# An expert stage written out without loops: eight buffers for each table, another order of groups, first weights fetched later

### Which function is being tuned?

```python
T, K = 512, 16                         # tokens, picks of a head; 8 heads
q = (ht @ w_q).reshape(T, 8, 2, 128)
s = einsum('thpc,hpnc->thpn', q, sub_keys)
...                                    # idx: best 16 of the sums of the best 16 of each half
a = einsum('td,tkd->tk', ht, u[idx])   # for each head
y += einsum('tk,tkd->td', softmax(best) * gelu_tanh(a), v[idx])
```

### What does the change do?

It rewrites the expert stage on four engines.

- Every hardware loop of the stage becomes straight code with constant waits. The copies of the indices (`UI`, `VI`), of the scores (`WS`) and of the activations (`HC`), and the products with `ZERO`, are gone: the gathers read `IDX`, the best-of-128 steps work in `Y` itself, and the dots read `H`.
- `u` has eight buffers, all of `G`. `v` has eight: four in `XT`, two in `SIG`, two in `H`. The dot's product goes back into its own `u` buffer. Diagonals have eight buffers. `AA` keeps eight groups.
- Groups come in another order: first heads 0 and 1 of all four blocks, then the other six heads of block 0, of block 1, and so on. The four blocks accumulate in eight banks.
- `v` runs behind `u`: `v_issued(u)` gives how many gathers of `v` stand ahead of gather `u`, none for the first 48 and then slightly over one for each, up to 480 of 512. Weights of group n are begun after dot `weighed_at(n)` and finished five dots later. The first gather of `v` waits until the wq stage has left its banks, since `XT` and `SIG` are read there.

```diff
-RING = 4
+PICKS = GROUPS * PEER_K
+U_RING = 8
+V_RING = 8
+DIAG_RING = 8
+V_BEHIND = 48
+A_RING = 8
...
+def group(n):
+
+    if n < 2 * NB:
+        return n // 2, n % 2
+    return (n - 2 * NB) // 6, 2 + (n - 2 * NB) % 6
...
+def v_issued(u):
+
+    return max(0, (u - V_BEHIND) * (PICKS - 32) // (PICKS - V_BEHIND))
+
+
+def weighed_at(n):
+
+    return max(36 + 6 * n, PEER_K * (n + 1))
...
+        UB = [G[:, k * D:(k + 1) * D] for k in range(U_RING)]
+        VB = ([XTF[:, k * D:(k + 1) * D] for k in range(4)] + [SIGF[:, k * D:(k + 1) * D] for k in range(2)]
+              + [H[:, 10 * T:12 * T], H[:, 16 * T:18 * T]])
...
+            for v in range(PICKS):
+                n, k = v // PEER_K, v % PEER_K
+                b = group(n)[0]
+                pe.wait_ge(diag_full, v + 1)
+                pe.wait_ge(v_loaded[v % V_RING], 16 * (v // V_RING + 1))
+                for half in range(2):
+                    mm = pe.matmul(ps[2 * b + half][:, :], DG[v % DIAG_RING],
...
+            def diagonal(v):
+
+                n = v // PEER_K
+                if v % PEER_K == 0:
+                    act.wait_ge(weights, n + 1)
+                if v >= DIAG_RING:
+                    act.wait_ge(v_done, v - DIAG_RING + 1)
+                act.activation(DG[v % DIAG_RING], ident, ACT.Copy, scale=GW[:, v:v + 1]).then_inc(diag_full, 1)
...
+            for u in range(PICKS + PEER_K):
+                if u in weighing:
+                    weigh(weighing[u])
+                for v in range(v_issued(u), v_issued(u + 1)):
+                    diagonal(v)
...
-            def gather(table, buf, index, loaded, k):
-                pool.indirect_dma_start(buf[k % RING], None, table,
-                                        bass.IndirectOffsetOnAxis(ap=index[:, k:k + 1], axis=0)
-                                        ).then_inc(loaded[k % RING], 16)
...
-                for k in range(PEER_K):
-                    if not last:
-                        hold(pool, "pool", dots, g * 16 + 16 + k + 13)
-                        gather(peer_u, UB, UI[(s + 1) % 2], u_loaded, k)
-                    hold(pool, "pool", v_done, g * 16 + k + 14)
-                    gather(peer_v, VB, VI[s], v_loaded, k)
...
+            def gather_u(u):
+
+                if u % PEER_K == 0:
+                    pool.wait_ge(picked, u // PEER_K + 1)
+                if u >= U_RING:
+                    pool.wait_ge(dots, u - U_RING + 1)
...
+            def gather_v(v):
+
+                if v == 0:
+                    pool.wait_ge(bank_free, POS["wq"] + 32 + 4)
+                if v >= V_RING:
+                    pool.wait_ge(v_done, v - V_RING + 1)
...
+            for u in range(PICKS):
+                for v in range(v_issued(u), v_issued(u + 1)):
+                    gather_v(v)
+                gather_u(u)
+            for v in range(v_issued(PICKS), PICKS):
+                gather_v(v)
...
-                    ch.link(dve.tensor_copy(WS, Y[:, ds(g * 256, 256)]))
+                    dve.wait_ge(sk_ready, h // 2 + 1)
...
+                if u in weighing:
+                    activated(weighing[u])
+                dve.wait_ge(u_loaded[u % U_RING], 16 * (u // U_RING + 1))
+                rows_u = UB[u % U_RING]
+                dve.tensor_tensor_reduce(out=rows_u, in0=rows_u, in1=tm(H, 0, D, group(n)[0]), scale=1.0,
+                                         scalar=0.0, op0=ALU.mult, op1=ALU.add,
+                                         accum_out=AA[n % A_RING][:, k:k + 1]).then_inc(dots, 1)
+                if n + 2 < GROUPS:
+                    route_step(n + 2, k)
+                if u - 4 in weighing:
+                    weighted(weighing[u - 4])
```

More of the change, by code:

```diff
@@ L87 @@
 _number(CC, [("ident", P), ("dist", 896), ("adm", P), ("slope", HEADS_B), ("cos", 128), ("sin", 128), ("iota", 16)])
+def group(n):
+    if n < 2 * NB:
+        return n // 2, n % 2
+    return (n - 2 * NB) // 6, 2 + (n - 2 * NB) % 6
+FIRST = {b: min(n for n in range(GROUPS) if group(n)[0] == b) for b in range(NB)}
+LAST = {b: max(n for n in range(GROUPS) if group(n)[0] == b) for b in range(NB)}
+def v_issued(u):
+    return max(0, (u - V_BEHIND) * (PICKS - 32) // (PICKS - V_BEHIND))
+def weighed_at(n):
+    return max(36 + 6 * n, PEER_K * (n + 1))
 def program(nc, x, xT, mem, wstream, fmvec, rows, norm_rows, consts, levels, subkeys, pT, peer_u, peer_v, out):
@@ L301, in program @@
         picked = sem("picked")
-        staged = sem("staged")
-        u_loaded = [sem(f"u_loaded{k}") for k in range(RING)]
-        v_loaded = [sem(f"v_loaded{k}") for k in range(RING)]
+        u_loaded = [sem(f"u_loaded{k}") for k in range(U_RING)]
+        v_loaded = [sem(f"v_loaded{k}") for k in range(V_RING)]
         sk_ready = sem("sk_ready")
@@ L774, in _ @@
                         mm.then_inc(bank_full, 1)
-            pe.wait_ge(zero_ready, 1)
             pe.wait_ge(bank_free, POS["wq"] + 32 + 4)
[L778 to L784, removed]
-                        for k in range(PEER_K):
[L786 to L793, removed]
+            for v in range(PICKS):
[5 more added lines that the diff above has]
+                    mm = pe.matmul(ps[2 * b + half][:, :], DG[v % DIAG_RING],
+                                   VB[v % V_RING][:, half * T:(half + 1) * T],
+                                   start=(n == FIRST[b] and k == 0), stop=(n == LAST[b] and k == PEER_K - 1),
                                    skip_group_check=True)
-                mm.then_inc(acc_full, 1)
-            pe.wait_ge(acc_free, 1 + NB)
+                mm.then_inc(v_done, 1)
+            pe.wait_ge(acc_free, NB)
             pe.wait_ge(loaded_p, 16)
@@ L1112, in _, with weigh @@
                     act.sem_inc(sk_ready, 1)
[L1114 to L1131, removed]
+            def weigh(n):
+                act.wait_ge(tanh_in, n + 1)
+                act.activation(EXPS, GW[:, n * 16:(n + 1) * 16], ACT.Exp, accum_out=SUMS)
+                act.activation(TH, GT, ACT.Tanh, scale=GELU_C).then_inc(tanh_out, 1)
@@ new lines, in diagonal @@
+            def diagonal(v):
[5 more added lines that the diff above has]
+                act.activation(DG[v % DIAG_RING], ident, ACT.Copy, scale=GW[:, v:v + 1]).then_inc(diag_full, 1)
+                if v % PEER_K == PEER_K - 1 and n == LAST[group(n)[0]]:
+                    b = group(n)[0]
+                    act.wait_ge(v_done, v + 1)
+                    act.activation(Y[:, b * D:b * D + T], ps[2 * b][:, :], ACT.Copy)
+                    act.activation(Y[:, b * D + T:(b + 1) * D], ps[2 * b + 1][:, :], ACT.Copy).then_inc(acc_free, 1)
@@ L1133, in projections @@
+            weighing = {weighed_at(n): n for n in range(GROUPS)}
+            for u in range(PICKS + PEER_K):
[3 more added lines that the diff above has]
+                    diagonal(v)
+            for v in range(v_issued(PICKS + PEER_K), PICKS):
+                diagonal(v)
             def projections(blocks):
@@ L1257, in pair @@
-            def pair(g, s, last):
-                if not last:
[L1260 to L1267, removed]
-                        hold(pool, "pool", dots, g * 16 + 16 + k + 13)
-                        gather(peer_u, UB, UI[(s + 1) % 2], u_loaded, k)
-                    hold(pool, "pool", v_done, g * 16 + k + 14)
-                    gather(peer_v, VB, VI[s], v_loaded, k)
@@ L1273, in _ @@
[L1273 to L1277, removed]
+            def gather_u(u):
[3 more added lines that the diff above has]
+                    pool.wait_ge(dots, u - U_RING + 1)
+                pool.indirect_dma_start(UB[u % U_RING], None, peer_u,
+                                        bass.IndirectOffsetOnAxis(ap=IDX[:, u:u + 1], axis=0)
+                                        ).then_inc(u_loaded[u % U_RING], 16)
@@ L1751, in route_step, with activated @@
                 if k == 15:
[L1752 to L1777, removed]
+                    ch.link(dve.tensor_scalar(GW[:, n * 16:(n + 1) * 16], BEST, BEST[:, 0:1], None, ALU.subtract))
+                    dve.tensor_copy(IDX[:, n * 16:(n + 1) * 16], PICK[:, 0:16]).then_inc(picked, 1)
+                    dve.wait_ge(picked, n + 1)
+            def activated(n):
+                a = AA[n % A_RING]
+                dve.wait_ge(dots, (n + 1) * PEER_K)
                 ch.link(dve.tensor_tensor(GT, a, a, ALU.mult))
@@ L1787, in _ @@
-            WEIGH_LINKS = 4
-            def two_groups(i, ahead):
-                if ahead:
-                    hold(dve, "dve", sk_ready, i + 2)
-                ch.link(dve.tensor_copy(HC, H[:, ds((i // (PEER_HEADS // 2)) * D, D)]))
-                for s in range(2):
-                    weigh(i * 2 + s, s, ahead)
-            dve.sem_inc(dots, 16)
-            def route(g):
-                for k in range(PEER_K):
-                    route_step(g, k)
-            ch.loop(2, ROUTE_LINKS, route)
@@ L1805, in _ @@
-            ch.loop(GROUPS // 2 - 1, 1 + 2 * (ROUTE_LINKS + WEIGH_LINKS), lambda i: two_groups(i, True))
```

(11 more changed lines are left out.)

46 lines of the change are left out of this document (17 added, 29 removed).

### What does the profiler show before the change?

The page is one execution under the profiler, slowest core; times in us unless marked ns, Lnnn a source line. Parts: engine busy times, 40 slices in busy tenths (PEclk is TensorE's granted clock), DMA queues, the critical chain, the costliest instruction groups (busy, mean ns, idle before and its releaser), DMA issues.

```text
span 3692.9 us, 36368 instructions
## 1 busy us (share of the span) xinstructions
PE 2985.0 (81%) x7956; PEld 1384.7 (37%) x7956; DVE 1816.9 (49%) x4167; ACT 719.1 (19%) x1605; POOL 1391.4 (38%) x1231
## 2 busy tenths in 40 slices
PE   8999779999669898788899867777777677677678
PEld 5444434454454444555444322222222222222224
DVE  0699322070451321388423466666666666666541
ACT  1110311021330112444311111111111111111111
POOL 0550000000110000033200477777777777777770
PEclk9999989999779999899999999899999989999999
DMA  5122011111001111001023799999999999999991
GB/s 205 68 79 80 27 53 68 68 69 68 1 0 57 72 69 71 0 24 46 31 83 114 268 346 347 340 344 349 351 352 349 338 344 348 352 339 352 355 335 58
DMA packets 159782, 666.78 MB, mean 181 GB/s; under 512 B 17568, under 2 KB 17952, under 8 KB 152480
## 3 DMA queue, kind: packets, MB, share of 16 engines
q0 software_dynamic: 147456, 536.94, 39.6%
q1 hardware_dynamic: 10768, 123.72, 9.0%
q10 hardware_dynamic: 1424, 4.75, 0.4%
HBM read 663.24 MB, written 2.10 MB: 180 GB/s over the span
## 4 chain that ended last, share of the span: by engine, by line
PE 36%; issue 34%; DMA 13%; DVE 8%; POOL 4%; ACT 4%; DVEq 1%; POOLq 0%; ACTq 0%
PE ps L401 10%; DMA G<-peer_u,H 9%; PE ps L629 6%; DMA G<-peer_v,H 5%; PE ps L789 4%; PE ps L666 3%; POOL G L1245 3%; PE ps L506 2%; PE ps L484 2%; PE ps L687 2%; PE ps L747 2%; DVE H L1771 1%; PE ps L475 1%; POOL H L1157 1%; PE ps L426 1%
## 5 line engine op out<-in xcount | busy, mean ns | idle before, releaser
L789 PE MATMUL ps<-G,H 128*128 128x512 f32 x2048 | 1073.4, 655 | 436.0 <-DMA G<-peer_v,H 262.7
L789 PEld LDWEIGHTS ps<-G,H 128*128 128x128 f32 x2048 | 376.1, 202 | 1133.3 <-issue 615.4
L401 PE MATMUL ps<-XT,W 128*128 128x512 f32 x1728 | 748.3, 594 | 11.4 <-issue 7.8
L1245 POOL DMA_INDIRECT G<-peer_u,H x512 | 554.3, 1083 | 289.8 <-issue 128.1
L1245 POOL DMA_INDIRECT G<-peer_v,H x512 | 542.0, 1059 | 183.5 <-issue 144.8
L401 PEld LDWEIGHTS ps<-XT,W 128*128 128x128 f32 x1728 | 326.8, 190 | 429.1 <-issue 423.3
L1771 DVE CUSTOM_DVE_ANT_0 H<-G,H 128x1024 f32<-128x1024 f32 x256 | 313.9, 1226 | 199.3 <-DMA G<-peer_u,H 127.2
L1771 DVE CUSTOM_DVE_ANT_0 MK<-G,H 128x1024 f32<-128x1024 f32 x256 | 314.0, 1227 | 184.6 <-DMA G<-peer_u,H 114.8
L1127 ACT ACTIVATE H<-C,H 128x128 f32<-128x128 f32 x512 | 195.1, 399 | 964.7 <-PE ps L789 922.8
L506 PE MATMUL ps<-W,Y 128*128 128x512 f32 x512 | 225.1, 601 | 28.1 <-DVE Y L1402 23.2
L1385 DVE SCALAR_TENSOR_TENSOR Y<-H,V,Y x360 | 243.0, 752 | 0.0
(11 more groups left out here) (272 smaller groups left out, 2749.4 us busy)
## 6 DMA issues: line engine op xcount, KB each, us to landing
W<-wstream SPq DMA_DIRECT2D x55, 2048.0 KB, 7.8
G<-peer_u,H POOLq DMA_INDIRECT x512, 6.2
G<-peer_v,H POOLq DMA_INDIRECT x512, 6.2
SIG<-rows ACTq DMA_DIRECT2D x5, 512.0 KB, 4.7
XT<-xT SPq DMA_DIRECT2D x1, 2048.0 KB, 21.6
X<-x SPq DMA_DIRECT2D x1, 2048.0 KB, 26.2
out<-X SPq DMA_DIRECT2D x4, 512.0 KB, 2.6
G<-mem SPq DMA_DIRECT2D x1, 1024.0 KB, 5.1
```

Of the source, the lines that this page charges most:

```text
L401: mm = pe.matmul(b[:, 0:rhs[k].shape[-1]], w[:, k, m * P:(m + 1) * P], rhs[k], start=(k == 0), stop=(k == KD - 1))
L789: mm = pe.matmul(ps[n][:, :], DG[k % RING], VB[k % RING][:, n * T:(n + 1) * T], start=False, stop=False, skip_group_check=True)
L1245: pool.indirect_dma_start(buf[k % RING], None, table, bass.IndirectOffsetOnAxis(ap=index[:, k:k + 1], axis=0)).then_inc(loaded[k % RING], 16)
```

### How long did it take before?

| what | value |
|---|---|
| three runs | 3705.53, 3715.19, 3705.14 us, median 3705.53 us |
| profiled execution, its own time | 3694.7 us |
| its span from the first to the last instruction | 3692.9 us |
| mean granted TensorE clock | 0.939 |
| TensorE, VectorE, ScalarE, GpSimd busy | 81%, 49%, 19%, 38% of the span |
| first gather, last gather of the expert stage | 2000.19 us, 3600.91 us |
| gathers in all | 512 of `u`, 512 of `v` |

### Did it help?

Run time went down by 5.2%.

Over ten runs each, the changed kernel takes 3510.66 us (3494.41 to 3532.89) against 3704.62 (3689.94 to 3719.84): ratio 0.9483, 95% interval 0.9458 to 0.9508, so 191 us or 5.2% less. The forecast was 3526 us, 179 less.

A forecast was written before the change was run, and what follows sets the result against it. GpSimd's issuing of gathers was taken as the bound: from 2086 us, 975 intervals of 1.372 us put the last gather at 3424, 177 us earlier; with 2 more, 179 less, 3526 us against 3705.5, range 3460 to 3665.

The forecast's parts named there:

- GpSimd's issuing as the limit: Expert stage: GpSimd issuing gathers sets the pace, 1.372 us each after the change where it was 1.507.
- The rival with the transfers capped at a gather every 1.464 us: Expert stage: about 358 GB/s for a core's HBM caps gathers, 3618 us; transfers or random meeting together 0.17.
- Waits for others and index copies go: Between GpSimd's gathers: 0.10 us of waits for others and 0.03 of index copies vanish per gather; 0.30 stays.
- The start: Expert stage's beginning: 48 gathers of `u` first, then first of `v` near 2086 us, its wait for wq's banks costing nothing.
- The delay by dots: GpSimd's gathers: VectorE's dots lengthen them from 0.94 to 1.07 us on average; this 0.13 stays.
- random meeting: Rival in the steady part: gathers meet dots at random, interval 1.51 us; together with the transfers rival 0.17.
- The last stretch: Gathers at the stage's end: the last 16 meet no dots, 16 × 0.13 = 2 us less.
- The sum: Whole kernel: 177 us from the last gather plus 2 make 179 less, 3516 profiled, 3526 as median.
- Refills of straight code: Rival on GpSimd: fetching straight code costs 2.8 us every 32 gathers, 87 us more, 3613; chance 0.06.
- A faster VectorE that blocks GpSimd more: Slower rival in the steady part: closer dots delay gathers, interval 1.62 us, 65 us more, 3770; chance 0.10.

The follow-up runs named there:

- Short dots: Changed kernel with every dot over 128 of the 1024 columns, output not the reference's: 3455.12 us, ratio 0.932 to the kernel before.
- dots from PSUM: Changed kernel with dots reading the activation from PSUM, groups by block: 3534.18 us, 0.9535 to the kernel before; with copies ahead of wq 3463.96 us, 0.9361.
- Half rows: Changed kernel with gathers of 512 columns in place of 1024 and dots that add where they multiplied: 3642.08 us, ratio 0.9827 to the kernel before.

### Why was the prediction right?

**GpSimd's issuing as the limit.** Held. The sum was 1.07 + 0.30 = 1.372; the profile has 1.069 + 0.303, interval 1.374. Short dots and dots from PSUM show that it was the queue with its delays, and not the transfers, although these stood at 100%. The rival with the transfers capped at a gather every 1.464 us (3618) falls with them: the measured 1.374, and 1.287 with dots from PSUM, decide.

**Waits for others and index copies go.** Held: from 0.403 us idle before a gather to 0.303 over the mixed stretch. The copies put back cost 48 us in the profile where the sum had 0.03 × 972 = 29 for them alone; the gap behind each copy (0.97 us behind a pair of them in the kernel before, put down to TensorE) had been counted under the waits.

**The start.** First gather at 1993.73 (near 1997 forecast); the 39 intervals from the ninth gather to the 48th at 1.845 us (1.93); first of `v` at 2079.35 (2086). It waited 0.07 us for its banks (0.37 idle in place of 0.30): wq's end and dot 40 fell together, where the forecast had 4 us between them. Of the 25.57 us that GpSimd stood before the change, the prediction gave half the reason. The row names VectorE's dots, and VectorE itself stood for the tanh of the first group, which lay in ScalarE's queue behind the last drains of wq:

```profile
2084.17 0.16 DVE L1782 RECIPROCAL H<-H 128x1 f32<-128x1 f32 x1 [24.22 <-ACT H L1122]
```

By this row GpSimd would have stood there with more buffers for `v` too (argued, not tried). The change also begins the first weights only after dot 36, and VectorE then waits 1.34 us for this tanh.

**The delay by dots.** The number was right, 0.13 for 0.13, and the reason only half, so there is luck in it. I argued that their number and length stay. Half rows had dots of the same number and length and a delay of 0.26. It stayed because the phase stayed: gathers that start within a dot did so 0.81 us after its start before the change and 0.83 after it. That equal transfers kept it is argued, not shown. The rival "random meeting", 1.51, was priced right for a case that half rows brought about (1.501) by a phase that was anything but random.

**The last stretch.** Wrong: the sum took all 32 gathers behind the last of `u` at 1.372, and 2 us off for 16 of them without dots. The last eighteen of the changed kernel go at 1.717, because TensorE's work on a pick is that long:

```profile
3418.44 3.60 PE L793 MATMUL ps<-SIG,MK 128*128 128x512 f32 x8
3421.87 3.60 PE L793 MATMUL ps<-H,MK 128*128 128x512 f32 x8
```

Two picks are eight rows of matmul and 3.43 us from start to start. The 32 last gathers took 51 us where the sum had 44, 7 more, which is what the start had won over the forecast; so the last gather stands at 3425.74 against 3424 by two errors that cancel. The kernel before showed the same pace in its last row: 0.94 + 0.78 = 1.72.

**The sum.** The forecast lies between two measures of the gain: 171 us from one profiled execution to the other (3694.7 to 3523.79) and 191 by the ratio. The profile ended 8 us above its 3516, half of that behind the last gather (96 us and not 92). The median is 15 us below its 3526, since the changed kernel's profiled execution lay 13 us above its median, where the forecast put the median 11 above. That these differences leave so little is luck.

**Refills of straight code.** None seen: GpSimd's longest "issue" wait in the mixed stretch is 0.3 us, where the loop had up to 2.8. **A faster VectorE that blocks GpSimd more** did not come: it waits for landings before 400 of 462 dots.

### What carries over to other kernels?

Where one queue issues all gathers, add up what it does per gather before trusting the transfers' busy share; every copy, gap and delay in it counts. A wait that VectorE inherits from a landing has a phase, and that phase decides whether it gets in the queue's way: take away what they share (here by reading one operand from PSUM: 0.94 us a gather, wherever it starts in a dot) and the phase no longer matters. Copies for such a plan belong ahead of long stages in their queue.

### What did the runs show of the hardware?

- A gather of 128 rows holds GpSimd 0.94 us and is followed by 0.30; if a dot with both inputs in SBUF delays it, it ends 0.81 us after the dot (mean of 341 in the changed kernel). With an input in PSUM there is no such delay (0.942 us mean over the mixed stretch).
- One core's gathers ran at 403 to 404 GB/s over 1200 us. The transfers' share was 1.00 at 383 GB/s already, so a share of 1.00 is no proof of the limit.
- Halving the bytes of each gather made the kernel slower by 3.6% by the ratios, as more of each dot was left when a gather started within it.
